# Every fourth weighted expert row of the first token block added by VectorE, not by a diagonal matmul

**Profiler page.** One profiled execution on the slowest core, in us unless ns is written; L12 is line 12 of the kernel. 1 busy time (PEld: TensorE's weight loads), 2 busy tenths in 40 slices (PEclk: granted clock), 3 DMA queues, 4 the chain that ended last, 5 costly groups with the idle time before them and its releaser, 6 DMA issues.

```text
span 1794.0 us, 18193 instructions
## 1 busy us (share of the span) xinstructions
PE 1536.3 (86%) x4668; PEld 830.7 (46%) x4668; DVE 1182.3 (66%) x2812; ACT 661.2 (37%) x1809; POOL 781.4 (44%) x585
## 2 busy tenths in 40 slices
PE   4999999988899998999998997777777777777877
PEld 3876888868345444444444442232333332233332
DVE  5167992343788856666666777766666777666666
ACT  3334332431578513333333333233333333333333
POOL 3431443431444515444443444455455444545552
PEclk9999999998999999999999999999999999999999
DMA  3221222257999988999999999999999999999998
GB/s 117 92 94 36 94 94 94 94 206 264 421 412 395 417 352 318 412 415 419 420 414 416 383 417 422 421 421 421 423 421 418 423 420 422 416 403 420 417 423 351
DMA packets 94136, 602.61 MB, mean 336 GB/s; under 512 B 10352, under 2 KB 12784, under 8 KB 28528
## 3 DMA queue, kind: packets, MB, share of 16 engines
q0 software_dynamic: 73728, 536.90, 72.7%
q1 hardware_dynamic: 20336, 64.88, 10.4%
HBM read 599.65 MB, written 2.10 MB: 335 GB/s over the span
## 4 chain that ended last, share of the span: by engine, by line
PE 21%; DMA 17%; DVE 15%; issue 10%; ACT 2%; POOL 1%; DVEq 0%; POOLq 0%
DMA arena<-in_uv,eidx 17%; PE banks L707 15%; DVE arena L1363 6%; PE banks L685 4%; PE banks L671 2%; POOL arena L1013 1%; DVE ireg L1292 1%; DVE kiT L1328 1%; ACT ireg L946 1%; DVE topi L1291 1%; DVE topi L1298 1%; DVE ireg L1321 1%; DVE ireg L1325 1%; DVE kiT L1295 1%; DVE kiT L1288 1%
## 5 line engine op out<-in xcount | busy, mean ns | idle before, releaser
L707 PE MATMUL banks<-arena,ireg 128*128 128x512 f32 x2048 | 962.9, 619 | 212.8 <-ACT ireg L946 212.6
L1013 POOL DMA_INDIRECT arena<-in_uv,eidx x512 | 617.6, 1206 | 738.2 <-PE banks L707 566.2
L707 PEld LDWEIGHTS banks<-arena,ireg 128*128 128x128 f32 x2048 | 386.2, 196 | 765.9 <-issue 420.9
L1363 DVE CUSTOM_DVE_ANT_0 arena<-arena,tokmaj 128x1024 f32<-128x1024 f32 x384 | 464.0, 1225 | 272.4 <-DMA arena<-in_uv,eidx 268.0
L938 ACT ACTIVATE kiT<-kiT 128x2 f32<-128x2 f32 (+1 forms) x258 | 52.4, 203 | 774.9 <-DVE kiT L1363 774.7
L976 POOL TENSOR_TENSOR w_lo<-arena,w_hi 128x1024 fp32r<-128x1024 f32 x61 | 149.1, 2445 | 237.4 <-ACT w_hi L735 237.4
L1363 DVE CUSTOM_DVE_ANT_0 arena<-arena,xn 128x1024 f32<-128x1024 f32 x128 | 158.3, 1257 | 74.1 <-DMA arena<-in_uv,eidx 73.7
L946 ACT ACTIVATE ireg<-cst,kiT 128x128 f32<-128x128 f32 x512 | 176.6, 390 | 20.3 <-PE banks L707 20.1
L735 ACT ACTIVATE w_hi<-arena 128x1024 fp32r<-128x1024 f32 x61 | 64.7, 1060 | 174.7 <-DMA arena<-in_w_units 174.5
L460 PE MATMUL banks<-x_hi,w_hi 128*128 128x512 f32 x328 | 128.8, 393 | 0.0
L462 PE MATMUL banks<-x_hi,w_lo 128*128 128x512 f32 x328 | 127.7, 389 | 0.0
(11 more groups left out here) (177 smaller groups left out, 1313.3 us busy)
## 6 DMA issues: line engine op xcount, KB each, us to landing
arena<-in_w_units SPq DMA_DIRECT2D x105, 512.0 KB, 3.4
arena<-in_uv,eidx POOLq DMA_INDIRECT x512, 12.1
arena<-in_x SPq DMA_DIRECT2D x4, 512.0 KB, 7.3
arena<-in_x SPq DMA_DIRECT2D x1, 2048.0 KB, 12.3
out_h<-arena SPq DMA_DIRECT2D x1, 1536.0 KB, 5.3
vreg<-in_keys_t SPq DMA_DIRECT2D x8, 128.0 KB, 12.3
arena<-in_rows SPq DMA_DIRECT2D x1, 512.0 KB, 13.2
kreg<-in_rows SPq DMA_DIRECT2D x1, 512.0 KB, 8.5
```

Source lines behind the costliest of these rows:

```text
L707: ins = pe.matmul(banks[:, 4 + 2 * (blk % 2) + s, :], diag[:, k % DIAGS, :], slots[:, slot(k), D + s * 512:D + (s + 1) * 512], start=(head ...
L1013: pool.indirect_dma_start(slots[:, slot(k), :], None, uv, bass.IndirectOffsetOnAxis(eidx[:, i % 2, k:k + 1], 0)).then_inc(row_in[slot(k)], 16)
L1363: dve.tensor_tensor_reduce(out=slots[:, slot(k), 0:D], in0=slots[:, slot(k), 0:D], in1=token, scale=1.0, scalar=0.0, op0=ALU.mult, op1=ALU ...
```

**Timings so far.**

| | before |
|---|---|
| median of 3 executions | 1795.35 us (1794.38 to 1797.87) |
| profiled execution: its time / its span | 1795.82 us / 1794.0 us |
| PE busy | 1536.3 us, 86% |
| DVE busy | 1182.3 us, 66% |
| POOL busy | 781.4 us, 44% |
| ACT busy | 661.2 us, 37% |
| gathers, issue to landing | 12.1 us median, 536.90 MB in all |
| chain that ended last | PE 21%, DMA 17%, DVE 15%, issue 10% |

**Computes.**

```python
h = h + merged @ w_o
hn = rms_norm(h, norm2_g)
# peer_layer, per block of 128 tokens (4 blocks), 8 heads, 16 experts a head
ue = peer_u[eidx]
ve = peer_v[eidx]
act = gelu(einsum('td,thkd->thk', xc, ue))
h = h + einsum('thk,thkd->td', g * act, ve)
```

**Change tried.** In iterations 0 to 7 (block 0), rows 2, 6, 10 and 14 of each head get no diagonal and no matmul. VectorE multiplies such a row's `v` by its weight and adds it into `resid[:, 0, :]` in one instruction, placed after the dot products of the next pair of rows. GpSimd waits for a new semaphore, `row_added`, before it reuses such a slot. Diagonal buffers and counts run over TensorE's rows only.

```diff
+BY_DVE = ((2, 6, 10, 14),) * PH
+
+def pe_steps(n):
+    return n - sum(PTOP * i + k < n for i, ks in enumerate(BY_DVE) for k in ks)
+
+def by_dve(n):
+    i, k = divmod(n, PTOP)
+    return i < len(BY_DVE) and k in BY_DVE[i]
...
+        row_added = sem("row_added")
...
                 for k in range(PTOP):
-                    pe.wait_ge(diag_done, r * PTOP + (i * PTOP + k + 1))
-                    for s in range(2):
-                        ins = pe.matmul(banks[:, 4 + 2 * (blk % 2) + s, :], diag[:, k % DIAGS, :],
-                                        slots[:, slot(k), D + s * 512:D + (s + 1) * 512],
-                                        start=(head == 0 and k == 0), stop=(head == PH - 1 and k == PTOP - 1))
-                    ins.then_inc(row_free, 1)
+                    if not by_dve(i * PTOP + k):
+                        n = pe_steps(i * PTOP + k)
+                        pe.wait_ge(diag_done, r * PTOP + (n + 1))
+                        for s in range(2):
+                            ins = pe.matmul(banks[:, 4 + 2 * (blk % 2) + s, :], diag[:, n % DIAGS, :],
+                                            slots[:, slot(k), D + s * 512:D + (s + 1) * 512],
+                                            start=(head == 0 and k == 0), stop=(head == PH - 1 and k == PTOP - 1))
+                        ins.then_inc(row_free, 1)
...
                             act.wait_ge(wts_done, r * PTOP + (n + 1))
+                            if by_dve(n):
+                                continue
+                            n = pe_steps(n)
                             act.wait_ge(row_free, r * PTOP + (n + 1 + RING - DIAGS))
-                            act.activation(diag[:, k % DIAGS, :], ident, ACT.Copy, scale=wts[:, k:k + 1]).then_inc(diag_done, 1)
+                            act.activation(diag[:, n % DIAGS, :], ident, ACT.Copy, scale=wts[:, k:k + 1]).then_inc(diag_done, 1)
...
-                    pool.wait_ge(row_free, r * PTOP + (i * PTOP + k + 1))
+                    n = i * PTOP + k - RING
+                    if n >= 0 and by_dve(n):
+                        pool.wait_ge(row_added, n + 1 - pe_steps(n))
+                    elif n >= 0:
+                        pool.wait_ge(row_free, r * PTOP + (pe_steps(n) + 1 + RING))
...
+            def add_row(n):
+                k, done = n % PTOP, n - pe_steps(n)
+                dve.wait_ge(wts_done, n + 1)
+                if done > 0:
+                    dve.wait_ge(row_added, done)
+                dve.scalar_tensor_tensor(resid[:, 0, :], slots[:, slot(k), D:2 * D], wts[:, k:k + 1], resid[:, 0, :],
+                                         ALU.mult, ALU.add).then_inc(row_added, 1)
...
-                dve.wait_ge(row_free, PTOP * PH * (b + 1) + RING)
+                dve.wait_ge(row_free, pe_steps(PTOP * PH * (b + 1)) + RING)
...
+                    for n in range(i * PTOP + 2 * j - 2, i * PTOP + 2 * j):
+                        if n >= 0 and by_dve(n):
+                            add_row(n)
                     if j == 0:
```

**Estimate beforehand.** Limits were to take turns: gathers mostly, TensorE in iteration 4, VectorE and the norm around 700 us. TensorE's relief of -6.9 us plus 3 us in iterations 1 to 3 gave about -4: 1791.3 us, range 1784 to 1799.

**Effect.** The kernel needs nearly the same time, 0.33% more.

The changed kernel takes 1801.66 us (median of 19 executions, 1797.49 to 1807.6); the kernel before, executed beside it, 1794.86 us (19 executions, 1788.96 to 1800.31). The ratio is 1.0033, with a 95% interval of 1.0024 to 1.0041: slower by 5.9 us (4.3 to 7.4). The profiled execution of the changed kernel took 1805.67 us and spans 1803.9 us. It is among the slower ones, so its trace overstates the loss (9.9 us between the two spans).

A forecast was written before the change was run, and what follows sets the result against it.

The forecast's parts named there:

- a row costs TensorE 1.72 us: TensorE, block 0: four rows cost 6.87 us, one 1.72, so a head loses 6.9 us of TensorE work.
- TensorE bounds iteration 4: Iteration 4, with the output projection: TensorE busy for all 20.00 us at 640 to 660 us, DMA share 0.83.
- The 6.9 us put down for it: Iteration 4: projection and rows, repeated four times, go from 68.7 to 61.8 us, a gain of 6.9 us.
- the relief brings nothing in the other iterations: Iterations 1 to 3, 6 and 7: full engines or DMA bound, so TensorE's relief brings about nothing.
- the adds cost 1 us a head in iterations 1 to 3: Iterations 1 to 3: adds fill VectorE's last gaps and late-freed slots delay gathers, 1 us a head, 3 us.
- the adds cost "about 0" around 700 us: Around 700 us: one or two adds in VectorE's full stretch, against TensorE's relief there, cost about 0.
- VectorE has room in iteration 4: Iteration 4: VectorE, busy for 9.21 of 20 us at 640 to 660 us, has room for the added instructions.
- the late release has a price: Iterations 1 to 3: slots free only after the next pair lands, gathers start later; part of 1 us a head.
- Its way to the other side: VectorE limits iterations 1 to 3 and norm: 19.6 us against 6.9 gained, partly hidden, 1802 us; slower had 0.19.

**Why the prediction was wrong.**

The main cause: the time of the 32 adds on VectorE. In iterations 1 to 3 and 5 (an iteration is one head of block 0) it makes dot products and weights come later, and with them free slots and new gathers. With the adds replaced by a no-operation and every wait kept (the 32 rows are then added nowhere), the kernel took 1787.34 us, 8.1 us less than before; with them it took 1801.66. So the adds cost 14.0 us (ratios 1.0033 and 0.9955) for 32 x 1.28 = 41 us of VectorE work, against 8.1 us that TensorE's relief, a quarter of its rows in block 0, gives. With all rows left on TensorE, 32 additions of zero of the same size on VectorE alone made the kernel 13.1 us slower (1809.15 us, ratio 1.0073).

Point by point:

- That a row costs TensorE 1.72 us, and that TensorE bounds iteration 4: right. With the change in iteration 4 alone, rows between two parts of the projection took 5.15 us for 6.87, and the kernel ended 5.6 us (3.6 to 7.7) earlier. The 6.9 us put down for it lie within that interval, but counted four groups of rows. TensorE's full stretch, from the first part of the projection to the last, was 61.8 us long already before, not 68.7, and holds three groups: 3 x 1.72 = 5.2 us. Ahead of the first part TensorE waited for a diagonal.
- That the relief brings nothing in the other iterations: nearly right. Relief in all eight, without the adds, is worth 8.1 to 8.3 us. Iterations 1 to 3 together took 124.4 us before and 124.0 with the relief alone; iteration 6 became 1.9 us shorter in the profile.
- That the adds cost 1 us a head in iterations 1 to 3, "that fills the last gaps of VectorE": this term failed by its size. By the profiles of the kernel with and without the adds these iterations differ by 3.0, 2.0 and 3.3 us (43.4, 45.1, 43.8 against 40.4, 43.1, 40.5). Of the 4 x 1.28 = 5.1 us a head, 39 to 64% lengthened the iteration. Single iterations scatter by up to 1.7 us, but the sums of the three do not overlap: 123.0 to 126.6 us in four profiles without VectorE's added work there, 127.3 to 132.3 in four with it. The gaps were not spare, though VectorE was busy for only 101 of 120 us from 500 to 620 us. By the trace, it waits for a gather in one place and works without a gap in another (19.30 of 20 us at 540 to 560); an add put there delays the dot products behind it until the next wait. That this is the way in which the gaps were lost is read from the trace, not tested.
- That the adds cost "about 0" around 700 us: wrong. Iteration 5 took 60.1 us with the adds and 56.7 without. In the profile one add held up GpSimd's gather for 6.23 us and the norm's multiplications behind it, after which the gathers ran at 304 GB/s for 20 us. This late release is not the whole of it: with zero adds and the slot freed early, by the row's dot product, the iteration still took 58.6 us.
- That VectorE has room in iteration 4: only for the projection's part. The stretch from its first part to its last took 56.7 us with all adds in place, as it did with those of iteration 4 alone. The iteration as a whole took 49.2 us with all adds and 47.2 without.
- That the late release has a price (the slot comes free only by the add, which stands behind the next pair's dot products): right where VectorE has the adds to do. With zero adds and an early release (by the dot product) the kernel took 1793.25 us, with the same adds and the late release 1798.54, 5.4 us more by the ratios (0.9987 and 1.0017; the ends of their intervals allow 1.3 to 9.5). Without VectorE's time, early and late release came to 1786.78 and 1787.34 us, but up to 6 us is open there. An add delays its own release and, as GpSimd's instructions wait in their order, the gathers behind it; this is a reading of the trace.

The sum in the measured terms, by the ratios: relief -8.3 us, VectorE's time with an early release +5.9, the late release on top of it +5.4, and 2.9 us that are not settled between the longer add, the reading of the row, and scatter. That is +5.9 us, the measured loss. The terms depend on the order in which they are taken: VectorE's time cost 5.9 us with TensorE relieved and 13.1 us with TensorE at its full load. The prediction had -6.9 for the relief, +3 for iterations 1 to 3 and 0 for iteration 5. Its way to the other side named VectorE as the limit of iterations 1 to 3 and of the norm and gave 1802 us. Direction and places were right, and 0.19 was too small a share for them. That the time fits 1801.66 us is partly luck: 19.6 us of cost against 6.9 gained would be 1808 us, the part said to hide was not worked out, and 5.4 us of the measured cost came with the late release, which this way left out.

Two causes that the traces might suggest are not the main one. The granted clock, here a mean over stretches at its two levels of 2.4 and 1.2 GHz, fell in the changed kernel (0.94 over 440 to 800 us, 0.98 before), where TensorE was busy for 287 of the 360 us and not for 330; but the kernel with the no-operation had 0.95 there and was the faster one, and the kernel before with VectorE's time added had 0.97 and was the slowest. Nor is it a slower add: all 32 took 1.274 to 1.334 us.

The Trainium skill, Perfetto Trace Analysis, section Optimization Strategy, says that the most contended engine can change between regimes of one kernel. The runs agree: the change gained 5.6 us where it was made in iteration 4 alone, whose projection keeps TensorE full, and lost 5.9 us where it was made in all eight iterations of block 0.

**What to carry to other kernels.**

Here, moving work from one engine to another paid in the stretch where the first was the limit and the second was not, and cost more than it gave elsewhere. Read the busy share of the receiving engine window by window, and do not take its waits for room, even if the transfers are saturated. In this case it was busy for 101 of 120 us, in places for 19 of 20, and about half of the moved work (8.3 of 15.4 us in three heads, by two profiles) made the stretch longer; another kernel may have another share. If the moved work also frees a buffer, ask what is queued behind that release in an engine that issues in order.

**What the runs showed of the hardware.**

The multiply-and-add of 128x1024 float32 from and into SBUF took 1.28 us with the weight read per partition and the row as input, and 1.22 us with the token as input and an immediate zero, in the median of 32 each; which of the two differences makes it was not tried.

While GpSimd multiplied the norm's blocks (715.15 us on, 6.94 us for three), a dot product that took 1.22 us elsewhere took 5.46 us in the changed kernel:

```profile
717.73 5.46 DVE L1396 CUSTOM_DVE_ANT_0 arena<-arena,xn 128x1024 f32<-128x1024 f32 x1
```

The kernel before had two such dot products, of 3.36 and 3.35 us. Over 1.22 us each that is 4.3 us in all, against 4.2 after, so the stretching is not part of the loss. The Trainium skill, SBUF — State Buffer, section Who interferes with whom, says that a VectorE instruction with two SBUF inputs contends with a GpSimd instruction that reads SBUF, and that the port pair they share is an exclusive lock. The trace agrees in that the dot product, which has two such inputs, took 5.46 us for 1.22 while the multiplications ran.
